# Moving the gate product to VectorE and the squared decay to ScalarE in a hybrid decoder step

## The edit

Four columns are added to the small table of derived vectors: -8 times the softplus, beside -4 times it. ScalarE writes the squared decay into `a2` as a second exponential with that scale, ahead of the decay itself; GpSimd's squares are gone. VectorE multiplies state and gate for two channel groups behind their two scans; GpSimd's products are gone. The waits follow.

```diff
                 def decay(k):
                     L = seg_len(k)
+                    q.wait_ge(s["v_der"], 3)
                     for c in range(4):
                         q.wait_ge(s["a_tanh"], 8 * k + 2 * c + 2)
+                        if k > 0:
+                            q.wait_ge(s["v_mix"], 4 * (k - 1) + c + 1)
+                            q.wait_ge(s["v_oh"], 4 * (k - 1) + c + 1)
+                        else:
+                            q.wait_ge(s["p_tree"], 6)
+                        act(a2[c][:, 0:L], tr[c][:, 0:L], AF.Exp, scale=dcol(D_H2C, c), bias=dcol(D_H2C, c)).then_inc(s["a_exp"], 1)
                         act(tr[c][:, 0:L], tr[c][:, 0:L], AF.Exp, scale=dcol(D_HC, c), bias=dcol(D_HC, c)).then_inc(s["a_exp"], 1)

                 def root(k):
                     L = seg_len(k)
                     for c in range(4):
-                        q.wait_ge(s["p_a2"], 4 * k + c + 1)
+                        q.wait_ge(s["a_exp"], 8 * k + 2 * c + 1)
                         act(a2[c][:, 0:L], a2[c][:, 0:L], AF.Sqrt, scale=-1.0, bias=1.0).then_inc(s["a_sqrt"], 1)
...
                 def recurrence(k, c2):
...
                         e.tensor_copy(out=oh[:, c, 0:1], in_=a2[c][:, Lp - 1:Lp]).then_inc(s["v_oh"], 1)
+                    for c in c2:
+                        q.wait_ge(s["pe_win"], 12 * (k + 1) + (4 if k + 1 < NSEG else 0))
+                        q.wait_ge(s["p_gap"], 1)
+                        q.wait_ge(s["a_gz"], 4 * k + c + 1)
+                        col = seg_col(k)
+                        e.tensor_tensor(out=H[:, c, col:col + L], in0=a2[c][:, 0:L], in1=gz[c][:, 0:L], op=ALU.mult).then_inc(s["v_mix"], 1)
...
             (GpSimd's program)
-                        for c in range(4):
-                            mix(k - 1, c)
-                    squares(k)
...
-                for c in range(4):
-                    mix(NSEG - 1, c)
                 state_terms()
...
             (TensorE, w_out_mm)
-                    q.wait_ge(s["p_mix"], 4 * k + 4)
+                    q.wait_ge(s["v_mix"], 4 * k + 4)
```

More of the change, by code:

```diff
@@ L22 @@
 V_CW, V_CB, V_BA, V_BX, V_LAM, V_PS, V_FCW, V_FCB, NV = 0, 16, 20, 24, 28, 32, 36, 180, 228
-D_HBA, D_HBX, D_HC = 0, 4, 8
+D_HBA, D_HBX, D_HC, D_H2C = 0, 4, 8, 12
 P0 = 384
@@ L116 @@
     "a_uid", "a_ge", "a_ysq",
-    "v_zero", "v_der", "v_pw", "v_n1xn", "v_zxs", "v_tap", "v_stap", "v_fixs", "v_fix", "v_xcb", "v_f1", "v_f", "v_fs", "v_scan",
+    "v_zero", "v_der", "v_pw", "v_n1xn", "v_zxs", "v_tap", "v_stap", "v_fixs", "v_fix", "v_xcb", "v_f1", "v_f", "v_fs", "v_scan", "v_mix",
     "v_oh", "v_x1", "v_n2xn", "v_ut", "v_yadd", "v_yst",
-    "p_set", "p_half", "p_n1r", "p_n2r", "p_yr", "p_gap", "p_zh", "p_a2", "p_mix", "p_olc", "p_hc", "p_gm", "p_tree",
+    "p_set", "p_half", "p_n1r", "p_n2r", "p_yr", "p_gap", "p_zh", "p_olc", "p_hc", "p_gm", "p_tree",
 )
@@ L297, in build_program @@
         stats = sb("stats", [128, 168])
-        der = sb("der", [128, 12])
+        der = sb("der", [128, 16])
         mhalf = sb("mhalf", [128, 1])
@@ L586, in _ @@
                 e.tensor_copy(out=H[:, :, C_REST - 3:C_REST], in_=H[:, :, P0 - 3:P0]).then_inc(s["p_gap"], 1)
[L588 to L595, removed]
                 def tree_no(k, c, n):
@@ L651, in gate_mult @@
                                     op=ALU.mult).then_inc(s["p_gm"], 1)
-                def squares(k):
-                    L = seg_len(k)
-                    for c in range(4):
[L656 to L661, removed]
                 for k in range(NSEG):
@@ L1014, in gz_out @@
                     if k > 0:
-                        q.wait_ge(s["p_mix"], 4 * (k - 1) + c + 1)
+                        q.wait_ge(s["v_mix"], 4 * (k - 1) + c + 1)
                     act(gz[c][:, 0:L], bank_of(("win", k, 8 + c))[:, 0:L], AF.Gelu_apprx_tanh).then_inc(s["a_gz"], 1)
@@ L1164, in _ @@
                 e.tensor_scalar(out=der[:, 8:12], in0=stats[:, 160:164], scalar1=-4.0, scalar2=None, op0=ALU.mult).then_inc(s["v_der"], 1)
+                e.tensor_scalar(out=der[:, 12:16], in0=stats[:, 160:164], scalar1=-8.0, scalar2=None, op0=ALU.mult).then_inc(s["v_der"], 1)
                 def n1_xn(j):
@@ L1234, in recurrence @@
                         q.wait_ge(s["v_f"], 4 * k + c + 1)
+                        q.wait_ge(s["a_exp"], 8 * k + 2 * c + 2)
                         if k == 0:
```

## The program it belongs to

```python
z = rmsnorm(x, norm1_g) @ w_in                 # zx, zg, zp
xc = causal_dwconv(zx)                         # 4 taps
r = sigmoid(xc @ wa + ba); i = sigmoid(xc @ wx + bx)
log_a = -8.0 * r * softplus(-lam)
a = exp(log_a)
mult = sqrt(-expm1(2.0 * log_a))               # sqrt(1 - a*a)
h = scan(h[t] = a[t] * h[t-1] + mult[t] * i[t] * xc[t])
lru_out = h * gelu(zg)
x = x + concat(lru_out, pool_mixer(zp)) @ w_out
x = x + (gelu(gate) * val) @ ffn_down          # gate, val: causal_dwconv(rmsnorm(x, norm2_g) @ ffn_up)
y = rmsnorm(x, final_g)
```

## The kernel as it stood

| | before |
|---|---|
| median of 3 runs | 793.28 us (791.67 to 793.88) |
| profiled execution | 793.03 us, span of its slowest core 791.5 us |
| TensorE busy | 726.0 us (92%) |
| VectorE busy | 507.3 us (64%) |
| ScalarE busy | 370.7 us (47%) |
| GpSimd busy | 301.6 us (38%) |
| chain that ended last, by engine | TensorE 77%, VectorE 6%, DMA 5%, issue 5%, ScalarE 3%, GpSimd 2% |

### One profiled run, no edit

The page is one execution under the profiler, slowest core; times in us unless marked ns, Lnnn a source line. Parts: engine busy times, 40 slices in busy tenths (PEclk is TensorE's granted clock), DMA queues, the critical chain, the costliest instruction groups (busy, mean ns, idle before and its releaser), DMA issues.

```text
span 791.5 us, 11495 instructions; the slowest of 8 cores (785.0 to 791.5 us)
## 1 busy us (share of the span) xinstructions
PE 726.0 (92%) x3690; PEld 361.5 (46%) x3690; DVE 507.3 (64%) x760; ACT 370.7 (47%) x617; POOL 301.6 (38%) x316
## 2 busy tenths in 40 slices
PE   1778796897889999999999999999999999999995
PEld 1335342443444455555555555555555444444442
DVE  2346959686878888878878888888877042222222
ACT  3369674866565555555555555555554021101111
POOL 6046437554556545345344334344346011000000
PEclk9999898999979999999999999999999999999998
DMA  9979259562997315550551341241235833332321
GB/s 197 144 213 196 73 143 223 102 159 67 180 208 195 111 49 80 80 81 2 79 81 15 41 54 19 36 54 22 32 54 88 195 132 134 107 107 106 107 81 53
DMA packets 77212, 81.14 MB, mean 103 GB/s; under 512 B 31712, under 2 KB 61792, under 8 KB 77152
## 3 DMA queue, kind: packets, MB, share of 16 engines
q1 hardware_dynamic: 41424, 55.99, 25.6%
q0 software_dynamic: 35728, 24.42, 22.9%
HBM read 78.66 MB, written 19.32 MB: 124 GB/s over the span
## 4 chain that ended last, share of the span: by engine, by line
PE 77%; DVE 6%; DMA 5%; issue 5%; ACT 3%; POOL 2%; DVEq 0%; POOLq 0%; ACTq 0%; SPq 0%
PE ps L884 33%; PE ps L940 22%; PE ps L878 10%; PE ps L862 7%; PE ps L813 4%; DMA sb_arena<-w_in 4%; DVE sb_arena L1249 3%; ACT sb_arena L961 3%; POOL sb_arena L625 1%; DVE sb_arena L1231 1%; DVE sb_arena L1197 1%; DMA sb_xa<-xp 1%; ACT L961 1%; DMA sb_vecs<-vecs 1%; POOL sb_H L595 1%
## 5 line engine op out<-in xcount | busy, mean ns | idle before, releaser
L1329 DVE SCALAR_TENSOR_TENSOR sb_arena<-ps,sb_vecs,sb_arena 128x832 f32<-128x832 f32 (+4 forms) x384 | 284.5, 772 | 63.8 <-ACT sb_arena L961 53.7
L884 PE MATMUL ps<-sb_H,sb_xa 128*128 128x418 bf16 (+1 forms) x1536 | 274.6, 339 | 0.3 <-issue 0.3
L961 ACT ACTIVATE sb_arena<-ps,sb_vecs 128x832 f32<-128x832 f32 (+6 forms) x184 | 162.4, 892 | 167.5 <-PE ps L884 136.3
L884 PEld LDWEIGHTS ps<-sb_H,sb_xa 128*128 128x128 bf16 x1536 | 150.2, 98 | 122.8 <-issue 0.7
L650 POOL TENSOR_TENSOR sb_arena<-sb_arena 128x832 bf16<-128x832 f32 (+1 forms) x72 | 125.1, 1738 | 192.0 <-ACT sb_arena L961 156.6
L961 ACT ACTIVATE sb_arena<-sb_arena 128x832 f32<-128x832 f32 (+5 forms) x126 | 102.8, 831 | 184.7 <-DVE sb_arena L1384 157.2
L813 PE MATMUL ps<-sb_H,sb_arena 128*128 128x448 bf16 (+4 forms) x480 | 100.1, 372 | 9.2 <-ACT sb_arena L961 6.0
L562 POOL TENSOR_SCALAR sb_stats<-sb_stats 128x1 f32<-128x1 f32 x51 | 15.8, 311 | 228.1 <-ACT sb_arena L961 226.7
L878 PE MATMUL ps<-sb_H,sb_xa 128*128 128x512 bf16 x384 | 86.6, 379 | 0.0
L1384 DVE TENSOR_TENSOR sb_arena<-ps,sb_arena 128x1024 f32<-128x1024 f32 x17 | 20.8, 1223 | 92.3 <-PE ps L940 92.3
L940 PE MATMUL ps<-sb_arena 128*128 128x512 bf16 x340 | 78.9, 379 | 0.0
(11 more groups left out here) (84 smaller groups left out, 527.2 us busy)
## 6 DMA issues: line engine op xcount, KB each, us to landing
sb_xa<-ffn_up POOLq DMA_DIRECT2D x24, 512.0 KB, 7.9
x1s<-sb_arena SPq DMA_DIRECT2D x17, 512.0 KB, 5.4
sb_arena<-x1s SPq DMA_DIRECT2D x17, 512.0 KB, 4.2
y<-sb_arena SPq DMA_DIRECT2D x17, 512.0 KB, 2.9
sb_xa<-xp SPq DMA_DIRECT2D x16, 512.0 KB, 7.5
sb_arena<-xp SPq DMA_DIRECT2D x16, 512.0 KB, 5.0
sb_arena<-ffn_down POOLq DMA_DIRECT2D x5, 512.0 KB, 11.1
sb_arena<-w_in POOLq DMA_DIRECT2D x2, 1024.0 KB, 26.5
```

The source lines that it names most:

```text
L884: ins = e.matmul(bk[:, SLOT_AT + n0 * i:SLOT_AT + n0 * i + UP_N[i]], lhsT=wt[:, kc, :], rhs=H[:, kc, c0 + n0 * i:c0 + n0 * i + UP_N[i]], s ...
L961: return e.activation(out=out, in_=in_, func=func, **kw)
L1329: e.scalar_tensor_tensor(out=o_, in0=i_, scalar=vcol(V_FCW, a * 48 + ch), in1=o_, op0=ALU.mult, op1=ALU.add).then_inc(s["v_ut"], 1)
```

## Expected

In the first 254 us TensorE often waits for other engines, so segment gains and losses reach the end: 2.9 + 1.9 + 1.0 + 0.9 - 1.9 - 1.9 - 1.7 = +1.2 us, giving 794.6 us, range 790.0 to 799.0 us.

## Timing with the edit

Change in run time: +0.72%.

The kernel after takes 798.03 us, the kernel before 793.15 us beside it (medians of 6 runs each). The ratio is 1.0072, 95% interval 1.0048 to 1.0097, taken from the means with one execution left out in which four cores ran at a lower clock: about 5.7 us slower (the two medians differ by 4.9). The profiled execution after spans 795.0 us on its slowest core, 791.5 us before; it was the fastest of its kernel (796.50 us), so single spans understate the loss.

The account below looks back on a forecast made before the run.

Parts of the forecast that it names:

- the case that was called likeliest: Whole kernel: time stays within 0.3% of the kernel before, chance 0.38.
- in the last segment GpSimd's four are hidden, and VectorE's cost about 0.9 us: Last segment: moving four products from GpSimd, where they are hidden, to VectorE loses about 0.9 us.
- Segment 0, four more exponentials delay everything by 2.9 us: Segment 0, before segment 1's taps: ScalarE works without pause, so four more exponentials lose about 2.9 us.
- A VectorE product in place of a GpSimd one: Behind the scans: 0.58 us products, collisions relieved; gains 1.9 us in segments 1 and 3, 1.7 in 4, none in 2.
- The second exponentials delay the second norm's sums, 1.9 us ahead of segment 2 and 1.0 us ahead of 3 and 4: Between segments: exponentials of about 2.7 us precede sums whose transposes ScalarE awaits; loses 1.9 us, then 1.0 us together.
- The way to slower that was named: Before segments 2, 3 and 4: delayed sums and transposes cost 2.7 us each, about 799.5 us; slower by over 0.3%: 0.36.

## Review

### Why the prediction was right in its range but wrong in one term

The prediction was no measurable change, +1.2 us, with a chance of 0.36 for slower by over 0.3%. The kernel became 5.7 us slower (ratio 1.0072): the 798.03 us lie inside the range of 790 to 799 us, but not in the case that was called likeliest. That the range held is partly luck. Its upper part was there for a loss between the segments, and the loss came behind them; and ahead of the up-projection, where +0.3 us had been added up, the kernel gained 2.4 us, which hid a part of the miss.

The main cause: with its products of state and gate gone, GpSimd starts its four operations on the samples' convolution state 3.6 us earlier after the first up-projection matmul (7.3 us for 10.9), and they collide with VectorE's last scan, last two products and a norm's product, right where TensorE waits for VectorE. TensorE's stretch from the first up-projection matmul to the last output projection grew from 11.9 to 18.3 us, the products themselves up to 1.8 us of it and the collision 4.6. With those four operations held back alone, and all else as in the change, the kernel took 792.03 us beside 790.88 for the kernel before, ratio 1.0017 instead of 1.0072. That the loss was not covered by the products' gain is due to the second exponentials: without them, the collision left in, the kernel was level with the one before (1.0007), and with neither of the two it was faster (787.21 beside 791.20 us, 0.9940). These runs were made on two chips; each ratio is against the kernel before on the same chip.

**The step that failed: "in the last segment GpSimd's four are hidden, and VectorE's cost about 0.9 us".** It measured 6.4 us there, and 1.8 us more behind it. The products themselves run at the pace that was assumed (0.45 us each); two pairs of them, 1.8 us, lie in the stretch. What was missed is that GpSimd takes up its next work as soon as the work ahead of it is gone. The prediction counted the collisions that the change removes and did not ask which ones it makes. The trace of the kernel before had the answer: the state operations stood right behind the last products, 1.5 to 1.9 us each.

**Segment 0, four more exponentials delay everything by 2.9 us: too large.** ScalarE's run there did double (2.93 to 5.75 us). The first taps of segment 1 came 1.0 us later in the change and 2.2 us later with the exponentials alone, but whole executions reach this point at different times. Counted on each core from ScalarE's first exponential, the taps start 9.2 to 9.5 us later in the kernels without the second exponentials and 11.0 us later in those with them: 1.5 to 1.8 us, on every core. The rest of the 2.8 us is given back on GpSimd. VectorE's norm ahead of those taps waits for GpSimd's reciprocal root (lines 562 and 564), and in the kernel before that stood behind the squares of the decay:

```profile
68.51 4.29 POOL L661 TENSOR_TENSOR sb_arena<-sb_arena 128x512 f32<-128x512 f32 x4 [3.50 <-ACT sb_arena L961]
72.89 0.22 POOL L562 TENSOR_SCALAR sb_stats<-sb_stats 128x1 f32<-128x1 f32 x1
```

In the kernel after the squares are gone, and the root starts as soon as ScalarE's sum is there:

```profile
73.55 0.22 POOL L562 TENSOR_SCALAR sb_stats<-sb_stats 128x1 f32<-128x1 f32 x1 [9.65 <-ACT sb_arena L937]
```

**A VectorE product in place of a GpSimd one: right.** A scan beside GpSimd took 2.06 us and takes 1.15 us; a product of 448 columns was put at 0.58 us and takes 0.58. The gain was put at 5.5 us for segments 1, 3 and 4 together, 1.7 to 1.9 us each. With the products alone moved those three gained 1.6, 1.8 and 2.1 us (in one execution 4.6 us under its median, compared across two chips), and with the state operations held back besides, on one chip, 1.7, 1.7 and 1.2 us. Segment 2, put at nothing, gained 1.7 and 0.5 us.

**The second exponentials delay the second norm's sums, 1.9 us ahead of segment 2 and 1.0 us ahead of 3 and 4: right in kind, wrong in place.** From the first output-projection matmul of segment 1 to the taps of segment 3 the kernels without them take 16.9 us and every kernel with them 19.2 us, 2.3 us for a place that was given a part of 1.0. Ahead of segment 2 the same measure rose from 21.3 to 21.9 us with the exponentials alone, less than its spread over the cores of one kernel (20.7 to 22.7 us), where 1.9 was charged as if there were no slack: the wait of 4.29 us for a transpose, which the prediction read, was that slack. Ahead of segment 3 the chain is ScalarE's own: it runs without idle time from its exponentials into the next segment's first operations, no transpose between. In sum, start included, the exponentials alone cost 5.3 us to the first up matmul (across two chips; by the ratio 1.0074 they cost 5.9 us in all); 5.8 us had been charged. That the sum fits while its parts do not is luck.

**The way to slower that was named** (delayed sums and transposes cost 2.7 us before each of segments 2, 3 and 4, time 799.5 us) is not what happened: the mixer up to the up-projection was 2.4 us shorter, not longer. Its 799.5 us also stood outside the prediction's own range. Two sums were slightly off: 793.28 + 1.2 is 794.5 us, not 794.6, and the way to slower adds up to 799.7 us.

### What to carry to other kernels

When work is taken off an engine, look at what stands next in its program: it moves up (here by 3.6 us, with 5.0 us of products taken away), and the question is beside what it will then run. Here one wait on that next work, together with leaving the squares on GpSimd, turned a change that cost 0.7% into one that gains 0.6%. And test the halves of a change that has two, and do not drop a half that measures as nothing: moving the products alone gave 1.0007, because a gain of some 6 to 7 us ahead of the up-projection and a loss of 7.6 us behind it cancelled.

### What the runs showed of the hardware

VectorE and GpSimd get in each other's way by operand, not by load. VectorE operations with both inputs in SBUF stretched beside the state operations: products 1.7 us for 0.45, the norm's product 2.51 us for 1.28. The taps, which read one input from PSUM, took 1.10 us each both beside those operations and without them. GpSimd's operations stretched too: 1.70, 2.01 and 1.74 us where the same three take 1.50 us each beside the taps. The Trainium skill, SBUF — State Buffer, section Who interferes with whom, says that a VectorE instruction with two SBUF inputs contends with a GpSimd instruction that reads SBUF, and that one with at most one SBUF input does not, outside the two-port modes. The trace agrees with both halves (3.47 us against 0.89 us for a pair of products; 8.80 against 8.79 us for eight taps).

In these runs a long idle gap of TensorE was followed by a lower clock, and a short one was not. The window of 20 us around the last output projection in the kernel before (busy time of PE, PEld, DVE, ACT and POOL with their counts, then the granted clock, the DMA share and GB/s):

```profile
250.00:270.00 20.00, 19.64 (x96) 9.10 (x94) 18.02 (x24) 8.80 (x14) 14.84 (x13) 1.00 0.53 155
```

The same window of the kernel after:

```profile
250.00:270.00 20.00, 14.75 (x56) 6.42 (x59) 16.00 (x17) 7.82 (x12) 6.43 (x7) 0.74 0.38 107
```

And with GpSimd's four operations on the samples' convolution state held back and all else as in the change, where that projection comes about 5 us earlier:

```profile
245.00:265.00 20.00, 17.77 (x85) 8.06 (x83) 17.85 (x25) 7.59 (x12) 12.39 (x10) 1.00 0.50 152
```

After 7.18 us without a matmul the granted clock fell to 0.74 in the mean, so part of the window ran at the lower of the two levels, 1.2 in place of 2.4 GHz: four matmuls of that projection take 1.91 us just behind the gap (from 256.48 us), where the first four take 1.02 us in the kernel before. With the products alone moved, a gap of 6.17 us was followed by 0.83 in a window of 20 us. After 2.23 us the clock stayed at 1.00. From that projection to the end the kernel after takes 1.8 us more than the one before (539.8 against 538.0 us), the one with the products alone moved 1.8 us more too (539.6 against 537.8 us), and with the state operations held back 0.8 us more (538.6 against 537.8 us). That the clock makes this difference is inferred from these rows; no run set the clock apart.
